# Weight blocks 5 to 13 cast straight into the ring in every tile, FFN2's eight blocks through scratch

## The diff under test

Blocks 5 to 13 join `SOFT`; 22, 24, 26 and 28 leave it. The list of blocks to be cast into scratch becomes 22 to 29, eight instead of thirteen, all cast in the prefix tiles; the five casts in the first main tile go. The last prefix tile no longer waits for the input of tile 5 before its casts. GpSimd gets new places in its program at which it issues ring loads.

```diff
-SOFT = tuple(range(14, 22)) + (22, 24, 26, 28)
-PREFIX_CASTS = (0, 2, 3, 3)
+SOFT = tuple(range(5, 22))
+PREFIX_CASTS = (0, 3, 3, 2)
...
-    CAST_REST = [5, 6, 7, 8, 9, 10, 11, 12, 13, 23, 25, 27, 29]
+    CAST_REST = list(range(22, 30))
...                                            # SyncE
             load_x(5)
-            load_rotary(4)
+            load_rotary(5)          # load_rotary(4) now stands ahead of load_x(5)
...                                            # GpSimd, prefix(st)
-                q.wait_ge(*x_in(st + 2, 0))
-                q.wait_ge(*x_in(st + 2, 7))
+                ahead = min(st + 2, NST)
+                q.wait_ge(*x_in(ahead, 0))
+                q.wait_ge(*x_in(ahead, 7))
                 cast(PREFIX_CASTS[st])
...                                            # first_main(st)
                 for j in range(4):
                     gated_in(st - 1, j)
+                load_blocks(walk_pos["xa", st, 3])
...
                 rope("q", st, 2)
-                cast(1)
                 decayed_k(st, 1)
                 rope("k", st, 3)
+                load_blocks(walk_pos["k", st, 3])
                 state_decay(st, 1)
                 rope("q", st, 3)
                 decayed_k(st, 2)
+                load_blocks(walk_pos["v", st, 3])
                 ret_gate(st, 0)
...
                 ret_gate(st, 1)
+                load_blocks(walk_pos["gr", st, 3])
...
                 gated_in(st, 1)
+                load_blocks(walk_pos["ga", st, 3])
...                                            # merge(st)
+                if st > NST:
+                    load_blocks(walk_pos["sa", st, 3])
                 if NST < st < LAST:
                     load_x(st + 1)
+                if st > NST:
+                    load_blocks(walk_pos["sa", st, 7])
                 for j in range(8):
                     merge_sum(st, j)
-                    if st == NST and j in (0, 4):
-                        cast(1)
                     load_blocks(walk_pos["pb", st, j])
...                                            # ffn(st)
-                    if st == NST and u in (4, 12):
-                        cast(1)
...
                 for t in range(4):
                     if nx:
                         state_decay(nx, t)
+                        if t == 3:
+                            load_blocks(walk_pos["f2", st, 19])
                         for c in ((), (1, 2), (3,), (4, 5))[t]:
                             square_sum("nf", st, c)
+                        if t == 3:
+                            load_blocks(walk_pos["f2", st, 23])
                         ret_gate(nx, t)
...
-                    load_blocks(walk_pos["f2", st, 4 * t + 3])
+                    load_blocks(walk_pos["f2", st, (3, 7, 15, 15)[t]])
                 if nx:
+                    load_blocks(walk_pos["f2", st, 27])
                     square_sum("nf", st, 6)
+                    load_blocks(walk_pos["f2", st, 31])
```

More of the change, by code:

```diff
@@ L661, in _ @@
             keep(4)
+            load_rotary(4)
             load_x(5)
-            load_rotary(4)
+            load_rotary(5)
             for i, (b, s, before, (_pos, freed)) in enumerate(w_loads):
-                if i == 2:
-                    load_rotary(5)
                 q.wait_ge(freed[0], freed[1])
```

## What the kernel has to compute

```python
h = rmsnorm(x, norm1_g)
xa, ga, q, k, v, gr, sa, sb = split(h @ w_in)            # 512 x6, 1024 x2
ya = gelu(ga) * rg_lru(causal_conv4(xa))
yb = silu(gr) * head_rmsnorm(retention(rope(q), rope(k), v))
m  = sigmoid(sa) * (ya @ w_a) + sigmoid(sb) * (yb @ w_b)
x  = x + m @ w_out
x  = x + square(relu(rmsnorm(x, norm2_g) @ w1)) @ w2
out = rmsnorm(x, norm_f_g)
```

## Where the time went without the edit

| | before |
|---|---|
| median of 3 runs | 1087.5 us |
| profiled execution, its own time | 1086.92 us |
| its span, slowest core (others from 1078.7) | 1085.4 us |
| TensorE matmul busy | 1014.8 us, 93% |
| VectorE / ScalarE / GpSimd busy | 515.9 / 499.5 / 466.2 us |
| software DMA queue q0 | 73.93 MB, 42.2% of 16 engines |
| hardware DMA queue q1 | 93.50 MB, 26.2% of 16 engines |
| HBM read / written | 229.28 MB / 27.26 MB |

### One profiled run, no edit

The page is one execution under the profiler, slowest core; times in us unless marked ns, Lnnn a source line. Parts: engine busy times, 40 slices in busy tenths (PEclk is TensorE's granted clock), DMA queues, the critical chain, the costliest instruction groups (busy, mean ns, idle before and its releaser), DMA issues.

```text
span 1085.4 us, 16740 instructions; the slowest of 8 cores (1078.7 to 1085.4 us)
## 1 busy us (share of the span) xinstructions
PE 1014.8 (93%) x5308; PEld 480.5 (44%) x5308; DVE 515.9 (48%) x775; ACT 499.5 (46%) x807; POOL 466.2 (43%) x479
## 2 busy tenths in 40 slices
PE   4898897879999999999999999999999999999997
PEld 1343333334444445444444454444444444474456
DVE  2879997664655414236554143355651432440013
ACT  3888983484545534234455342344554333233211
POOL 1243245346439844215288532062686430426400
PEclk9999999899999999999999999999999999999999
DMA  8899989555969994476467845763777466569632
GB/s 180 240 232 187 196 146 129 105 185 117 193 141 159 164 220 116 175 261 175 101 143 146 181 112 174 249 193 111 154 148 165 117 173 214 118 116 160 164 105 78
DMA packets 25924, 174.78 MB, mean 161 GB/s; under 512 B 2896, under 2 KB 5072, under 8 KB 6992
## 3 DMA queue, kind: packets, MB, share of 16 engines
q0 software_dynamic: 8976, 73.93, 42.2%
q1 hardware_dynamic: 16000, 93.50, 26.2%
q10 hardware_dynamic: 864, 6.29, 1.4%
HBM read 229.28 MB, written 27.26 MB: 236 GB/s over the span
## 4 chain that ended last, share of the span: by engine, by line
PE 73%; DVE 7%; issue 6%; DMA 5%; ACT 5%; POOL 3%; DVEq 0%; ACTq 0%; POOLq 0%; SPq 0%
PE psF L903 19%; PE psF L890 16%; PE psP L726 11%; PE psP L748 8%; PE psF L849 3%; DMA sb_wring<-scr 3%; PE psF L726 3%; PE psX L841 3%; PE psY L841 2%; DVE sb_R L1506 2%; DMA sb_wring<-wblk 2%; ACT L957 1%; PE psS L716 1%; PE psP L882 1%; PE psF L882 1%
## 5 line engine op out<-in xcount | busy, mean ns | idle before, releaser
L890 PE MATMUL psF<-sb_h,sb_wring 128*128 128x512 bf16 x976 | 221.1, 379 | 2.5 <-ACT sb_rl L1226 2.2
L903 PE MATMUL psF<-sb_hid,sb_wring 128*128 128x512 bf16 x928 | 209.6, 379 | 0.0
L1965 POOL TENSOR_TENSOR sb_hid<-sb_rl 128x512 bf16<-128x512 f32 x128 | 137.5, 1078 | 128.3 <-ACT sb_rl L1226 125.5
L726 PE MATMUL psP<-sb_h,sb_wring 128*128 128x512 bf16 x608 | 151.7, 389 | 13.2 <-DVE sb_h L1456 8.9
L748 PE MATMUL psP<-sb_wring,sb_h 128*128 128x512 bf16 x592 | 143.2, 386 | 11.8 <-DMA sb_wring<-scr 7.0
L890 PEld LDWEIGHTS psF<-sb_h,sb_wring 128*128 128x128 bf16 x976 | 95.0, 98 | 118.9 <-issue 5.3
L1226 ACT ACTIVATE sb_rl<-psF 128x512 f32<-128x512 f32 x124 | 73.6, 596 | 140.8 <-PE psF L890 107.9
L903 PEld LDWEIGHTS psF<-sb_hid,sb_wring 128*128 128x128 bf16 x928 | 88.3, 98 | 98.6
L726 PEld LDWEIGHTS psP<-sb_h,sb_wring 128*128 128x128 bf16 x608 | 59.7, 99 | 93.9 <-issue 30.1
L1620 DVE TENSOR_TENSOR sb_x<-psF,sb_x 128x512 f32<-128x512 f32 x53 | 36.5, 689 | 133.2 <-PE psF L903 119.9
L748 PEld LDWEIGHTS psP<-sb_wring,sb_h 128*128 128x128 bf16 x592 | 57.6, 99 | 83.2 <-issue 18.8
(11 more groups left out here) (225 smaller groups left out, 1468.4 us busy)
## 6 DMA issues: line engine op xcount, KB each, us to landing
sb_wring<-scr SPq DMA_DIRECT2D x67, 1024.0 KB, 7.1
sb_wring<-wblk POOLq DMA_DIRECT2D x52, 1024.0 KB, 11.6
scr<-wblk POOLq DMA_DIRECT2D x13, 1024.0 KB, 18.0
sb_x<-xt SPq DMA_DIRECT2D x10, 1024.0 KB, 18.1
outT<-sb_x ACTq DMA_DIRECT2D x6, 1024.0 KB, 6.7
scr<-sb_wring SPq DMA_DIRECT2D x5, 1024.0 KB, 31.1
sb_x<-xt POOLq DMA_DIRECT2D x2, 1280.0 KB, 9.0
sb_x<-xt SPq DMA_DIRECT2D x4, 512.0 KB, 8.2
```

Source lines behind the costliest of these rows:

```text
L726: ins = pe.matmul(out, lhsT=w3[:, c, cols], rhs=h1(st)[:, c, :], start=(c == 0), stop=(c == 7))
L890: ins = pe.matmul(out, lhsT=w3[:, c, (u % 4) * 128:(u % 4 + 1) * 128], rhs=H[1][:, c, :], start=(c == 0), stop=(c == 7))
L903: ins = pe.matmul(out, lhsT=w3[:, f, :], rhs=hid[:, f, :], start=(f == 0), stop=(f == 31))
L1965: p.tensor_tensor(out=hid[:, u, :], in0=rl[u % 2], in1=rl[u % 2], op=ALU.mult).then_inc(sems["p_hid"], 1)
```

## Measured

The kernel now needs 1.6% more time.

The changed kernel takes 1104.78 us (median of four), against 1087.55 us before: a ratio of 1.0156, with a 95% interval of 1.0142 to 1.017. It is slower by 1.6%, where 1081.5 us, 0.6% less, was forecast.

What follows compares the result with a forecast made beforehand. TensorE, busy in 93% of the span, was taken as the bound. From 1087.5 us, minus 8.7 at tile 4's entry, plus 3 in the merges, gave 1081.8, rounded to 1081.5 us; range 1076 to 1090.

Steps and rivals of the forecast that it cites:

- the gain forecast at the entry to tile 4: Entry to tile 4: gr lands by 175 to 181, ahead of TensorE's need at 184.6; wins about 8.7 us.
- TensorE hardly waits from tile 4's merge on: From tile 4's merge on: TensorE hardly waits, so the change can lose only by a late ring block; 3 us allowed.
- The merges cost 3 us: Merges of tiles 4, 5 and 6: ring blocks come late, behind x loads or the first merge sum; 1 us each.
- FFN2's blocks from the hardware queue cost nothing: FFN2: loading its blocks from the hardware queue should cost nothing.
- The strongest way to the other side: Four merges: TensorE waits 4 us each for blocks 11 to 13, entry win half realised, 1099 us; slower overall 0.19.

## Looking back

### Why the prediction was wrong

The changed kernel takes 1104.8 us against 1087.6, 1.6% more. The main cause of the loss is not a transfer that comes late but the place of an issue: in FFN1 of tiles 4 to 6 GpSimd now issues the load of the next tile's gr block (block 5 of the weights) at step 11, right ahead of a VectorE instruction with two SBUF inputs, and this one stands for 4.78 us and not 0.7. That costs 9 to 12 us on each core, where the kernel as a whole lost 17. With that load moved two steps later, and nothing else, the kernel took 1095.0 us, 1.0070 of the kernel before and not 1.0156, or 9.3 us less; with that load alone put into the kernel before, it took 1099.7 us, 1.0109, or 11.8 us more. The second cause is that the gain forecast at the entry to tile 4 did not come: two casts of weight blocks into scratch, sent out earlier, delayed the gr block and the sine and cosine tables. With these two casts taken out of the prefix the changed kernel took 1090.9 us, 1.0041, or 12.5 us less, so against the forecast this is the larger of the two. With both edits it took 1079.1 us, 0.9955 of the kernel before on the same chip; the forecast for the change as it stands was 0.9945.

Point by point:

- *TensorE hardly waits from tile 4's merge on, so the only loss there can be a ring block that comes late.* This is the step that failed first. It looked for new waits only among transfers. The new issues in GpSimd's program, 0.6 us each, were put at nothing without a reason, and VectorE's instructions beside them were not looked at. TensorE had no slack in FFN1: VectorE's rotation behind the held instruction empties a PSUM bank, TensorE waited 2.3 us for it, and in some tiles another 1.7 us went to the lower clock level behind the wait, 2.4 to 4.2 us a tile, 8.9 to 12.4 us a core. The forecast had no term for this.
- *The entry to tile 4 gives 7.0 us of waiting for gr and 1.7 us of half clock, as two casts go out 15 us earlier.* This step failed too, and the term that it had wrong is the landing of gr: it counted 11.6 us from issue to landing, or 18 behind the casts, so 175 to 181 us, and measured were 29.3 to 31.7 us, at 189.8 to 192.3. The two waits themselves were sized about right: with the last two casts out of the prefix gr landed after 12.7 to 15.0 us, both waits went, and from 120 to 200 us core 5 gained 10.7 us on the kernel before. But the DMA engines of core 5 are 0.97 busy from 90 to 160 us in the kernel before, and casts sent earlier take their time from what shares the engines. That was gr, and also the 256 KB of sine and cosine tables of tile 4, for which the sum had no term: they landed 54.5 us after their issue and not 32.2 on core 5, and TensorE waited 10.9 us for VectorE, which waited for the tables. In the kernel before, the wait for tile 5's input ahead of the casts had held them back until that input had landed, and the tables with it. The Trainium skill, "DMA: Bandwidth & Descriptors", section "Queues, rings and completion order", states that each DMA engine takes turns between the queues it has work for. The runs show only what came of sharing, a hardware-queue transfer that took 54.5 us with five casts about and 36.3 with three; the turns themselves no run here shows.
- *The merges cost 3 us, 1 in each of tiles 4, 5 and 6, as ring blocks come late behind the x loads.* About right in sum: with both other causes taken away, cores lose 0 to 5 us there. The share of tile 4 was put too low, up to 3.2 us were measured. In tile 5 block 12 was issued right behind the second x load and waited for, 1.2 us on core 5.
- *FFN2's blocks from the hardware queue cost nothing.* Right: TensorE's 928 matmuls of FFN2 stand with no idle time before them, and a load from scratch lands in 5.4 us in the median, against 7.1 before.
- *The strongest way to the other side* was put at 1099 us by waits for blocks 11 to 13 in each merge. The time went that way and further, through waits of another kind.

On the held instruction: the Trainium skill, "SBUF — State Buffer", section "Who interferes with whom", states that a VectorE instruction with two SBUF inputs contends with a GpSimd instruction that reads SBUF, and that the pair of ports they share is an exclusive lock. The traces agree: the instruction with two SBUF inputs was stretched from 0.7 us to 4.78, and the rotation behind it, with one input in PSUM, took its usual 0.68 us. They also go further. With a copy of the same length in the load's place, on the kernel before (1085.6 us, 1.0014), VectorE was held for 0.5 us, to the end of one GpSimd instruction; with the software load there it was held for 4.1 us, over five. That a software transfer is needed is shown by this pair of runs, and the kernel with the copy has a second case, held for 3.8 us behind a cast into scratch that was there before. Why VectorE is not let in at the boundaries behind such an issue stays open, and a hardware queue's issue in that place was not tried.

### What to carry to other kernels

When a transfer moves to another engine's program, ask what that engine's neighbour does in the next five microseconds: look at the instructions with two SBUF inputs behind the issue, not at the engine's busy share. Where the DMA engines are full, an earlier issue is a swap, so list all that has to land in the stretch and who waits for it. And align the two traces instruction by instruction: steps of the same size on all cores pointed to FFN1 at once, where a table of waits showed 6.9 us among many.

### What the runs showed of the hardware

- A software transfer issued by GpSimd ahead of back-to-back arithmetic of its own held a `scalar_tensor_tensor` of VectorE for 4.1 us, until GpSimd's first gap. The kernel before had one such case per tile already, a scan of 5.27 us (1.84 us is the median of the scans of core 5) behind a load issued 2.1 us earlier, with no wait of TensorE over 0.7 us from 360 to 420 us.
- It happens only close behind the issue, and mostly lasts as long as GpSimd goes on without a gap. Of 272 VectorE instructions held over two or more of GpSimd's, in seven traces, none began more than 2.4 us after the issue of a GpSimd transfer; 264 ended where GpSimd stood idle for more than 0.03 us, and eight, with a second issue inside the hold, at a boundary without such a gap.
- The held instruction took the same time each time: 4.76 to 4.79 us in 24 of 24 cases (three tiles, eight cores) of the changed kernel.
- A wait of TensorE of 2.3 us in FFN1 was followed by eight matmuls in 1.89 us in 10 of the 24 cases of the changed kernel and in 2.30 to 3.56 us in the others; what decides it stays open.
- Two more casts of 1 MB in flight made a 1 MB cast load of the ring land after 29.3 to 31.7 us and not 12.7 to 15.0, and 256 KB on the hardware queue after 45.1 to 55.3 us and not 35.5 to 37.3.
